# Attention in slots of two key steps

**Profile.** How to read it: one execution, slowest core, us unless ns; L and a number is a source line. 1 busy time by engine, 2 the same in 40 slices (tenths; PEclk the granted TensorE clock), 3 DMA queues, 4 the chain that set the end, 5 groups by cost and what they waited for, 6 DMA issues and landing times. The chain is left out here.

```text
span 4089.6 us, 49640 instructions
## 1 busy us (share of the span) xinstructions
PE 3793.5 (93%) x19436; PEld 2796.1 (68%) x19436; DVE 2062.1 (50%) x3360; ACT 873.3 (21%) x1706; POOL 1118.7 (27%) x710
## 2 busy tenths in 40 slices
PE   6998899788999999999989979988889999999998
PEld 4786433443788888888868843334448888888886
DVE  5232544454376666666572234444545555555555
ACT  3111344343120000000031124443422000000002
POOL 0011476553211111111131126664602111111112
PEclk8999899898999999999989979998989999999999
DMA  6754132322412221122215442224150111101111
GB/s 236 225 177 139 37 74 65 100 75 81 150 47 73 73 70 53 59 73 73 63 51 187 136 104 68 70 56 118 49 187 31 42 42 42 42 31 35 38 42 52
DMA packets 264807, 344.08 MB, mean 84 GB/s; under 512 B 66314, under 2 KB 192684, under 8 KB 264448
## 3 DMA queue, kind: packets, MB, share of 16 engines
q1 hardware_dynamic: 215000, 283.45, 21.8%
q10 hardware_dynamic: 49576, 57.45, 5.4%
HBM read 273.67 MB, written 72.16 MB: 85 GB/s over the span
## 5 line engine op out<-in xcount | busy, mean ns | idle before, releaser
L2162 PE MATMUL bank<-h_hi,w_hi 128*128 128x512 f32 (+1 forms) x2496 | 906.0, 363 | 18.8 <-issue 14.5
L2163 PE MATMUL bank<-h_lo,w_hi 128*128 128x512 f32 (+1 forms) x2496 | 886.0, 355 | 0.0
L2164 PE MATMUL bank<-h_hi,w_lo 128*128 128x512 f32 (+1 forms) x2496 | 886.0, 355 | 0.0
L1980 DVE SCALAR_TENSOR_TENSOR xT<-bank,mods,xT 128x512 f32<-128x512 f32 (+1 forms) x816 | 534.2, 660 | 268.6 <-PE bank L2164 256.6
L2162 PE MATMUL bank<-m_hi,w_hi 128*128 128x512 f32 (+1 forms) x1536 | 555.2, 361 | 17.0 <-DVE xT L1980 17.0
L2164 PE MATMUL bank<-m_hi,w_lo 128*128 128x512 f32 (+1 forms) x1536 | 549.1, 358 | 0.0
L2163 PE MATMUL bank<-m_lo,w_hi 128*128 128x512 f32 (+1 forms) x1536 | 548.8, 357 | 0.0
L2162 PEld LDWEIGHTS bank<-h_hi,w_hi 128*128 128x128 f32 x2496 | 473.4, 190 | 100.9 <-issue 33.1
L1853 DVE TENSOR_REDUCE mp<-bank 128x1 f32<-128x512 f32 (+1 forms) x576 | 354.0, 657 | 371.0 <-PE bank L2275 370.8
L2163 PEld LDWEIGHTS bank<-h_lo,w_hi 128*128 128x128 f32 x2496 | 473.5, 190 | 73.2 <-issue 7.7
L2164 PEld LDWEIGHTS bank<-h_hi,w_lo 128*128 128x128 f32 x2496 | 473.1, 190 | 66.9
(11 more groups left out here) (191 smaller groups left out, 4150.9 us busy)
## 6 DMA issues: line engine op xcount, KB each, us to landing
stage<-in_w_mlp SPq DMA_DIRECT2D x64, 1024.0 KB, 5.3
nx_w<-in_w_ada SPq DMA_DIRECT2D x16, 1536.0 KB, 9.5
stage<-in_w_in SPq DMA_DIRECT2D x18, 1024.0 KB, 6.3
ada_h<-in_w_ada SPq DMA_DIRECT2D x16, 1024.0 KB, 8.2
rope_t<-in_k_rope SPq DMA_DIRECT2D x28, 512.0 KB, 4.4
rden<-s_rden SPq DMA_DIRECT2D x32, 320.0 KB, 4.4
ada_w<-in_w_ada SPq DMA_DIRECT2D x4, 2048.0 KB
stage<-in_w_out SPq DMA_DIRECT2D x8, 1024.0 KB, 6.2
```

The source lines that it names most:

```text
L1980: dve.scalar_tensor_tensor(out=x, in0=bank[:, bk, :n], scalar=mods[l][:, gate + k, cd:cd + 1], in1=x, op0=ALU.mult, op1=ALU.add).then_inc( ...
L2162: x = pe.matmul(out, a_hi, b_hi, start=first, stop=False)
L2163: pe.matmul(out, a_hi, b_lo, start=False, stop=False)
L2164: return x, pe.matmul(out, a_lo, b_hi, start=False, stop=last)
```

**Old kernel.**

| | before |
|---|---|
| median of 3 runs | 4092.43 us (4085.09 to 4097.27) |
| the profiled execution, its own time | 4090.91 us |
| its span in the profile | 4089.6 us |
| PE busy | 3793.5 us (93%) |
| VectorE busy | 2062.1 us (50%) |
| ScalarE busy | 873.3 us (21%) |
| GpSimd busy | 1118.7 us (27%) |

**Reference program.**

```python
# kind B: differential attention, 4 heads, every query against 1536 keys
p1 = softmax(q1 @ k1.T * scale); p2 = softmax(q2 @ k2.T * scale)
o_b = (p1 - lam * p2) @ v
# kind A: neighbourhood attention with a bias table and a mask, plus 512 cached keys
p = softmax(concat([where(cmask, q @ k_loc.T * scale + bias, -inf), q @ k_ctx.T * scale]))
# kind D: window of 3 x 128 keys, plus 512 cached keys and a sink
p = softmax(concat([where(valid, q @ k_loc.T * scale, -inf), q @ k_ctx.T * scale, sink]))[:-1]
```

**Modification.** A slot holds two key steps of a job; a layer has 96 slots. In a slot TensorE issues piece, (maxima row,) scores, piece, scores, a third piece if there is one, and then the values of the slot before. Scores and maxima rows take turns in one ring of two pairs of banks (2 and 3, 4 and 5); the output has bank 6 alone. Pieces, scores, reductions and exp signal once for both heads, and reductions, exp and the bias addition of kind A are one instruction for both; the addition writes into `prob`, whose ring grows from 4 to 5. The masked maxima write back to their bank instead of to `junk`. ScalarE's loads of heads, values and bias are issued by SyncE, ahead of its handling of the denominators. GpSimd's scaling of outputs goes to VectorE.

```diff
-LAG = 2
-ROW_LEAD, PIECE_LEAD, HEAD_LEAD = 3, 5, 8
+ROW_LEAD, PIECE_LEAD, HEAD_LEAD = 2, 3, 4
+SUM_SLOTS, SUM_LAG = 2, 2
...
+def score_bank(what):
+    return 2 + 2 * (TURN[what] % 2)
...
-    NP_RING = 4
+    NP_RING = 5
...
 # TensorE
             def piece(j, p):
...
+                if pieces_out[0]:
+                    pe.wait_ge(s1_max, l * PIECES + pieces_out[0])
                 for x in range(2):
-                    if pieces_out[0]:
-                        pe.wait_ge(s1_max, l * 2 * PIECES + 2 * pieces_out[0] - 1 + x)
...
-                    pe.matmul(bank[:, x, :n], q[rows, q0:q0 + P], k[rows, key0:key0 + n], start=True, stop=True
-                              ).then_inc(s1_full, 1)
+                    mm = pe.matmul(bank[:, x, :n], q[rows, q0:q0 + P], k[rows, key0:key0 + n], start=True, stop=True)
+                mm.then_inc(s1_full, 1)
...
-            for s in range(STEPS + SUM_LAG):
-                if s < STEPS:
-                    scores(*STEP_JOB[s])
-                    for g in SLOT_PIECES[s]:
-                        piece(*PIECE_JOB[g])
-                    if s in ROW_AT:
-                        max_row(ROW_AT.index(s))
-                if LAG <= s < STEPS + LAG:
-                    values(*STEP_JOB[s - LAG])
+            for s in range(NS + SUM_LAG):
+                if s < NS:
+                    j, steps = SLOTS[s]
+                    todo = [PIECE_JOB[g] for g in SLOT_PIECES[s]]
+                    for x, i in enumerate(steps):
+                        if x < len(todo):
+                            piece(*todo[x])
+                        if x == 0 and s in ROW_AT:
+                            max_row(ROW_AT.index(s))
+                        scores(j, i)
+                    for jp in todo[len(steps):]:
+                        piece(*jp)
+                if 1 <= s <= NS:
+                    for i in SLOTS[s - 1][1]:
+                        values(SLOTS[s - 1][0], i)
                 if s in SUM_AT:
                     sums(SUM_AT.index(s))
...
 # VectorE
+                dve.wait_ge(s1_full, l * PIECES + g0 + 1)
+                if tab is None:
+                    dve.tensor_reduce(mp[j % 2][:, :, t, y], bank[:, 0:2, :n], AX.X, ALU.max).then_inc(s1_max, 1)
+                    return
...
+            for s in range(NS):
+                j, steps = SLOTS[s]
+                for x, i in enumerate(steps):
+                    piece_at(s, x)
+                    if (j, i) in ADD_INDEX:
+                        add_bias(j, i)
+                for x in range(len(steps), len(SLOT_PIECES[s])):
+                    piece_at(s, x)
                 if s in RECIP_AT:
-                    invert(RECIP_AT.index(s))
-                if s - 1 in PAIR_AT:
-                    lower_pair(*PAIR_AT[s - 1])
+                    invert(RECIP_AT[s])
+                if s in SCALE_AT:
+                    scale(SCALE_AT[s])
+                if s in PAIR_AT:
+                    for c in PAIR_CHUNKS[s]:
+                        lower_pair(PAIR_AT[s], c)
```

More of the change, by code:

```diff
@@ L201, with slots @@
 NV = NJ // NCH
-LAG = 2
-ROW_LEAD, PIECE_LEAD, HEAD_LEAD = 3, 5, 8
+ROW_LEAD, PIECE_LEAD, HEAD_LEAD = 2, 3, 4
+SUM_SLOTS, SUM_LAG = 2, 2
+def slots():
+    out = []
+    for j in range(NJ):
+        n = n_steps(j)
+        out += [(j, list(range(i, min(i + 2, n)))) for i in range(0, n, 2)]
+    return out
+SLOTS = slots()
+NS = len(SLOTS)
+FIRST_SLOT = [next(s for s in range(NS) if SLOTS[s][0] == j) for j in range(NJ)] + [NS]
+SLOT_OF = {STEP0[j] + i: s for s, (j, steps) in enumerate(SLOTS) for i in steps}
 def piece_slots():
-    need = [0] * STEPS
+    need = [0] * NS
     for j in range(NJ):
-        at = STEP0[j] - PIECE_LEAD
-        for s in range(max(at, 0), STEPS):
+        for s in range(max(FIRST_SLOT[j] - PIECE_LEAD, 0), NS):
             need[s] = max(need[s], PIECE0[j + 1])
-    kinds = [JOBS[j][0] for j in range(NJ) for _ in range(n_steps(j))]
-    done = [0] * STEPS
+    done = [0] * NS
     done[-1] = PIECES
-    for s in range(STEPS - 1, 0, -1):
-        done[s - 1] = max(need[s - 1], done[s] - (2 if kinds[s] == "A" and s % 2 else 1))
+    for s in range(NS - 1, 0, -1):
+        done[s - 1] = max(need[s - 1], done[s] - (3 if JOBS[SLOTS[s][0]][0] == "A" else 2))
     for v in range(2, NV):
-        for s in range(STEP0[(v - 1) * NCH] + HEAD_LEAD):
+        for s in range(FIRST_SLOT[(v - 1) * NCH] + HEAD_LEAD):
             done[s] = min(done[s], PIECE0[v * NCH])
@@ L226, with ring_turns @@
 FIRST_PIECES = max(PIECE0[1], PIECES_DONE[0] - 1)
-SLOT_PIECES = [range(max(PIECES_DONE[s - 1] if s else 0, FIRST_PIECES), max(PIECES_DONE[s], FIRST_PIECES)) for s in range(STEPS)]
+SLOT_PIECES = [list(range(max(PIECES_DONE[s - 1] if s else 0, FIRST_PIECES), max(PIECES_DONE[s], FIRST_PIECES))) for s in range(NS)]
 PIECE_JOB = [(j, p) for j in range(NJ) for p in range(n_pieces(j))]
 STEP_JOB = [(j, i) for j in range(NJ) for i in range(n_steps(j))]
[L232 to L239, removed]
+MAXIMA_AT = [next((s for s in range(NS) if PIECE0[j + 1] - 1 in SLOT_PIECES[s]), -1) for j in range(NJ)]
+ROW_AT = [max(FIRST_SLOT[j] - ROW_LEAD, -1) for j in range(NJ)]
+assert all(MAXIMA_AT[j] < ROW_AT[j] or ROW_AT[j] < 0 for j in range(NJ)) and len(set(ROW_AT)) == NJ
+TAKE_AT = [FIRST_SLOT[j + 1] + 1 for j in range(NJ)]
+def ring_turns():
+    turns = []
+    for s in range(-1, NS):
+        if s in ROW_AT:
+            turns.append(("row", ROW_AT.index(s)))
+        if s >= 0:
+            turns += [("step", STEP0[SLOTS[s][0]] + i) for i in SLOTS[s][1]]
+    return turns
+RING = ring_turns()
+TURN = {what: n for n, what in enumerate(RING)}
+def score_bank(what):
+    return 2 + 2 * (TURN[what] % 2)
 def sum_groups():
@@ L245, in sum_groups @@
     for j, (kind, _, _, c, _) in enumerate(JOBS):
-        n, g = n_steps(j), SUM_STEPS if kind == "B" and c < 2 else n_steps(j)
+        n = n_steps(j)
+        g = 2 * SUM_SLOTS if kind == "B" and c < 2 else n
         gs += [(j, i, min(i + g, n)) for i in range(0, n, g)]
     return gs
-SUM_STEPS, SUM_LAG = 4, 4
 SUMS = sum_groups()
@@ L255 @@
 SUM_LAST = {j: g for g, (j, _, i1) in enumerate(SUMS) if i1 == n_steps(j)}
-SUM_AT = [STEP0[j] + i1 - 1 + SUM_LAG for j, _, i1 in SUMS]
+SUM_AT = [SLOT_OF[STEP0[j] + i1 - 1] + SUM_LAG for j, _, i1 in SUMS]
 SUM_OF = {STEP0[j] + i: g for g, (j, i0, i1) in enumerate(SUMS) for i in range(i0, i1)}
+assert len(set(SUM_AT)) == NSUM
 def opens_sum(s):
@@ L416 @@
 NAO, NAO_RING = (len(PAIRS) + 2) * NCH, 2
[L418 to L424, removed]
+RECIP_AT = {FIRST_SLOT[(v + 1) * NCH] + 6: v for v in range(NV - 1)}
+SCALE_AT = {FIRST_SLOT[(v + 1) * NCH] + 8: v for v in range(NV - 1)}
+PAIR_AT = {FIRST_SLOT[(v + 1) * NCH] + 9 + min(c, 1): v for v in PAIRS if v < NV - 1 for c in range(2)}
+PAIR_CHUNKS = {s: ((0,) if s == FIRST_SLOT[(v + 1) * NCH] + 9 else (1, 2)) for s, v in PAIR_AT.items()}
 A_TAB = 7 * 16
@@ L602, in trunk @@
             lst.append(a)
-    NP_RING = 4
+    NP_RING = 5
     prob = []
-    for s in range(NP_RING):
+    for s in range(NP_RING - 1):
         a, off = at(f"prob{s}", [P, 2, 512], F32, off)
@@ L615, in trunk @@
     o_ad, off = at("o_ad", [P, TOK], F32, off)
[L616 to L619, removed]
+    a, off = at("prob_last", [P, 2, 512], F32, off)
+    prob.append(a)
     assert off <= C0
@@ L627, in trunk @@
     mcol = [put(f"mcol{i}", [P, 2, 4], F32R) for i in range(2)]
-    m_neg = [put(f"m_neg{i}", [P, 512], F32R) for i in range(2)]
+    m_neg = [put(f"m_neg{i}", [P, 512], F32R) for i in range(3)]
     den_sb = [put(f"den_sb{i}", [P, 512]) for i in range(2)]
@@ L757, in load_head, with load_bias @@
                     e.dma_start(k[x * 64:(x + 1) * 64].bitcast(F32), s_k["D"][part, h2 * 64:(h2 + 1) * 64]).then_inc(sm, 16)
-    def load_bias(eng, l, h2):
+    def load_bias(eng, l, h2, w):
+        tab, sm = ((na_q, bq_in), (na_k, bk_in))[w]
         for x in range(2):
[L762 to L765, removed]
+            for half, c0, r, n in BIAS_PARTS[w]:
+                eng.dma_start(tab[half * 64:half * 64 + 64, x, c0:c0 + n * GRID_W],
+                              s_toe[l, 2 * h2 + x, w, :, r * GRID_W:(r + n) * GRID_W]).then_inc(sm, 16)
     def load_values(e, l, v):
@@ L1158, in _ @@
                     settle(sp)
-                    load_bias(sp, l, 0)
+                    load_bias(sp, l, 0, 0)
+                    load_bias(sp, l, 0, 1)
+                if kind == "D" and h2 == 0:
+                    sp.wait_ge(s1_max, l * PIECES + PIECE0[v * NCH])
+                    settle(sp)
+                    load_bias(sp, l, 1, 0)
+                if v and v + 1 < NV:
+                    load_head(sp, l, v + 1)
+                    if VALUES_FIRST[v + 1]:
+                        load_values(sp, l, v + 1)
+                if kind == "D" and h2 == 0:
+                    sp.wait_ge(s2_add, l * NADD + ADD0[v * NCH])
+                    settle(sp)
+                    load_bias(sp, l, 1, 1)
+                if v == NV - 1:
```

(173 more changed lines are left out.)

77 lines of the change are left out of this document (20 added, 57 removed).

**Effect.** Change in run time: -0.23%.

The changed kernel takes 4081.31 us (median of 17 runs, 4075.21 to 4085.89) against 4090.28 us of the kernel before (17 runs, 4079.55 to 4099.73): ratio 0.9977, 95% interval 0.9969 to 0.9985, 9 us less. The profiled execution has a span of 4079.9 us, with PE busy 3723.8 us (91%), VectorE 2085.7, ScalarE 846.8 and GpSimd 1075.7 us. Outside the attention little moved: its first piece starts at 403.4 us instead of 401.1, from its end in layer 1 to its start in layer 2 there are 1413.1 us before and 1413.7 after, and behind its end in layer 2 1109.6 and 1109.0.

A forecast was written before the change was run, and what follows sets the result against it. TensorE was taken to set the pace in the first four head pairs, also waiting for VectorE and ScalarE in the last four. Terms: +58 - 36 - 44 + 10 = -12 us, giving 4080 us, range 4030 to 4135.

The forecast's parts named there:

- The new wait inside a slot: First four head pairs: TensorE's second piece waits for both banks, 0.8 us in 36 slots a layer, 58 us added.
- Waits removed in the B pairs: First four head pairs: waits of maxima rows, 12.2 us a layer, and scores on prob, 6.0, go; about 36 us, two layers.
- The A and D pairs: Last four head pairs: waits behind ScalarE, rows and pieces shrink by 54 us, third pieces give back some 10.
- The wait behind exp: Last four head pairs: most of TensorE's 11.2 us of waiting behind ScalarE was to go.
- The half of the wait for masked pieces: Last four head pairs: half of the 17.4 us wait for pieces was to go; three pieces a slot still wait.
- Scaling on VectorE: Output scaling moved to VectorE: 1,280 columns, some 1.6 us, stalls about half of its 16 turns; 10 us more.
- One output bank: Output: the single bank is emptied before TensorE's next values, so it costs nothing.

**Why the prediction came out near, and where it was wrong.**

The measured time is 4081.31 us, against 4090.28 before; the prediction said 4080. The ratio of 0.9977 lies inside the 0.3% that the prediction counted as no change, with a chance of 0.22; its likeliest outcome was faster, with 0.44. The main cause of the small difference is one part of the change that takes back nearly all that the others bring: the two piece banks are handed back once, when one reduction has emptied both. With the handback of each bank restored in the changed kernel and all else kept, it took 4012.4 us; so this part costs 69 us, and everything else is worth 77 us against the kernel before. The sum came out near by luck: several of its terms were wrong or missing, on both sides, and they made each other good.

- **The new wait inside a slot (said: 36 slots a layer, 0.8 us each).** Right in mechanism and nearly in size: 38 waits, most of them near 0.84 us and one of 3.96, make up the 33.8 us in layer 1's B pairs. With the order changed to piece, scores, values, piece, scores, values the wait was filled, the B pairs took 27 us a layer less and the kernel 4028.45 us.
- **The opening (not in the prediction).** This is the step that failed: the sum looked at slots alone. Before the first scores there are 16 pieces with nothing between them, at a granted clock of 0.50. With two handbacks a piece takes 1.58 us, with one 2.55. The opening went from 29.1 to 44.7 us, +31 us for both layers; with the one handback put alone into the kernel before it took 43.9 us, and that kernel 4151.95 us in all. The reasoning used for the slots would have found it: filling and reducing in turn instead of at once.
- **Waits removed in the B pairs (said: 36 us for both layers).** They went: the waits of the maxima rows of 12.2 and 12.0 us and those for exp of 6.0 and 4.2 us in the two layers, 34 us, are gone. Not foreseen were a new wait of 5.6 to 6.6 us a layer for a head's keys, now loaded on SyncE's queue (no run tests why they land late), and, in our favour, 8.6 us less busy time in layer 1. Most of it lies in the values: their wide matmuls took 107.6 us before and 99.7 after. In the timeline four of them followed by another kind take 1.01 us, eight in a row 1.77 (525.27 to 527.04), 0.25 us less than twice four, and a slot has one passage to another kind where two steps had two. When the values were spread again, busy time rose by 4.6 us in the B pairs of layer 1 and by 10.1 us in the others, some 3 of these by the clock.
- **The A and D pairs (said: 44 us less for both layers; measured: 66).** The direction was right and the size too small. The wait behind exp was named, its source was not: ScalarE's queue issued 16 loads of a bias table for 10.3 us, and no exp ran for 9.7 us. In the kernel before, moving the loads to SyncE alone only exchanged it for a wait of VectorE of 8.1 us (4091.67 us); moving them and issuing the query half earlier brought 13 us (4076.22 us). The clock was left out of the sum: TensorE spent some 52 of 262 us at 1.2 GHz before and 32 of 225 after, which is an estimated 10 us a layer. The half of the wait for masked pieces that was to go did not: 24.1 us behind VectorE's pieces (18.2 masked, 5.9 plain) became 29.6 (22.6 and 7.0). The move of the maxima rows was not run by itself; that their 6.9 us a layer fell to 1.2 is read from the waits, and how much of the 66 us is theirs stays open.
- **The tail (not in the prediction).** The tails of both layers took 9 us less. TensorE's wait for a table of the Fourier mix, 11.6 and 9.3 us before, is gone, because SyncE issues that load some 37 us earlier; a wait of 5.8 us a layer for the output bank, told below, took half of it back. This is read from the waits; the earlier load was not run by itself.
- **Scaling on VectorE (said: 10 us).** Mis-sized, it costs 21: with it back on GpSimd the changed kernel took 4060.07 us. I priced one pass over 1,280 columns at 1.6 us (measured 1.49), and left out the addition of the two halves: 3.54 us, because it first had to wait for GpSimd's running addition, whose own time stretched from 2.37 to 3.28 us; behind it TensorE stood for 3.96 us, and its next matmuls ran at a granted clock of 0.50. That place, once in each layer, costs an estimated 6 us a layer; in the profiled executions the B pairs of both layers are 8 us shorter with the scaling on GpSimd and the tails 5, and the rest of the 21 was not traced to a wait. By the Trainium skill, "SBUF — State Buffer", section "Who interferes with whom", a VectorE instruction with two SBUF inputs contends with a GpSimd instruction that reads SBUF, and the contention is an exclusive lock. The trace agrees: VectorE's addition, begun at 644.15 us, ended 1.35 us after GpSimd's had ended at 646.34.
- **One output bank (said: costs nothing).** True but for one place in each layer. At the end of the attention ScalarE is still splitting the pair before for its store and waits for that store's DMA, empties the bank only at 968.38 us, and the values of the last job stand for it for 5.77 us; 11.6 us in both layers. Two banks held no one up there before. With scaling back on GpSimd it was 7.3 us.

**What to carry to other kernels.**

Merging two signals and two instructions into one saves an engine's time and can cost the pipeline's: while one engine empties bank 0 and another fills bank 1, the pair costs little more than the longer of the two (1.58 us a piece here, with 1.29 us of reductions), and with one handback it costs their sum (2.55 us, from 1.22 and 1.23). Look for the place where nothing else fills the gap (here the opening and two pieces round one scores), and either keep a handback for each bank or put enough other work between. And price a move to another engine by all the instructions that go with it, what they share with the engine left behind, and whose queue has to issue the loads in time.

**What the runs showed of the hardware.**

- VectorE's additions and scalings with two inputs in SBUF and GpSimd's additions took turns: 1.48 and 2.37 us alone, up to 3.54 and 3.42 us beside each other.
- A queue that issues DMAs holds up its engine's own work: 16 issues of about 0.64 us each on ScalarE's queue, 10.3 us in all, kept exp away for 9.7 us, and TensorE for 7.8 us.
- Two stops of TensorE, of 3.96 and 7.79 us, were followed by matmuls at a granted clock of 0.50 where it had been 1.00: in the changed kernel from 648.8 to 654 us, two of 512 columns in 1.22 us instead of 0.73; in the kernel before from 797.9 to 802 us, six of 256 columns in 1.01 us instead of 0.62.
- One reduction of 1,024 columns over two banks took 1.23 us, two of 512 took 1.29 us: joining them saved 0.06 us, and the lost overlap cost 0.84 us each time.
- With one handback the kernel before ran its layer 2 B pairs at a granted clock of 0.91 instead of 0.94 at nearly the same waits (288.7 us against 276.8); this was not explained.
